# Two-layer streaming encoder: the scaling and adding of all tiles behind each sub-layer put on VectorE

**Profile.** The page is one execution under the profiler, slowest core; times in us unless marked ns, Lnnn a source line. Parts: engine busy times, 40 slices in busy tenths (PEclk is TensorE's granted clock), DMA queues, the critical chain, the costliest instruction groups (busy, mean ns, idle before and its releaser), DMA issues.

```text
span 1097.2 us, 20376 instructions
## 1 busy us (share of the span) xinstructions
PE 1074.0 (98%) x7343; PEld 1043.8 (95%) x7343; DVE 677.2 (62%) x1232; ACT 534.6 (49%) x930; POOL 253.0 (23%) x384
## 2 busy tenths in 40 slices
PE   9999999999999999999989999899999999999998
PEld 8789989999999999999989888899999999999997
DVE  5876547777777753335874655577777777433364
ACT  5365454555555543334654444545555555433353
POOL 5500135222333311003300102432223333100020
PEclk9999999999999999999998999999999999999999
DMA  9623342555555555544544343455555555555431
GB/s 237 179 69 89 114 135 70 161 165 159 152 145 146 149 154 155 150 144 130 142 128 116 96 115 107 124 97 164 161 166 145 149 152 153 148 150 148 152 115 49
DMA packets 281575, 150.39 MB, mean 137 GB/s; under 512 B 5561, under 2 KB 278145, under 8 KB 281521
## 3 DMA queue, kind: packets, MB, share of 16 engines
q1 hardware_dynamic: 278832, 144.20, 46.7%
q0 software_dynamic: 2544, 5.40, 1.7%
q10 hardware_dynamic: 144, 0.05, 0.0%
HBM read 145.54 MB, written 4.08 MB: 136 GB/s over the span
## 4 chain that ended last, share of the span: by engine, by line
PE 92%; DVE 5%; ACT 1%; issue 1%; DMA 1%; POOL 0%; SPq 0%; ACTq 0%; DVEq 0%
PE bank L670 27%; PE bank L672 26%; PE bank L671 26%; PE bank L694 2%; PE bank L697 1%; DVE wl L1466 1%; DVE hL L1470 1%; PE bank L712 1%; PE bank L1046 1%; DVE xT L1500 1%; PE bank L734 1%; DVE hidden_lo L1929 1%; PE bank L720 1%; PE bank L937 1%; DMA xtok<-in_x_sample 1%
## 5 line engine op out<-in xcount | busy, mean ns | idle before, releaser
L1466 DVE TENSOR_TENSOR wl<-raw,wh 128x1024 fp32r<-128x1024 f32 x270 | 333.7, 1236 | 252.6 <-ACT wh L1169 250.7
L670 PE MATMUL bank<-hH,wh 128*128 128x320 f32 x1280 | 400.5, 313 | 1.1 <-DVE mix L1515 1.0
L672 PE MATMUL bank<-hH,wl 128*128 128x320 f32 x1280 | 396.5, 310 | 0.0
L671 PE MATMUL bank<-hL,wh 128*128 128x320 f32 x1280 | 396.5, 310 | 0.0
L1169 ACT ACTIVATE wh<-raw 128x1024 fp32r<-128x1024 f32 x270 | 284.4, 1055 | 194.8 <-PE bank L672 179.1
L670 PEld LDWEIGHTS bank<-hH,wh 128*128 128x128 f32 x1280 | 241.4, 189 | 5.1 <-issue 3.3
L671 PEld LDWEIGHTS bank<-hL,wh 128*128 128x128 f32 x1280 | 241.4, 189 | 0.0
L672 PEld LDWEIGHTS bank<-hH,wl 128*128 128x128 f32 x1280 | 241.3, 189 | 0.0
L670 PE MATMUL bank<-hidden_hi,wh 128*128 128x320 f32 x720 | 223.4, 310 | 0.5 <-ACT mix L1360 0.5
L672 PE MATMUL bank<-hidden_hi,wl 128*128 128x320 f32 x720 | 222.5, 309 | 0.0
L671 PE MATMUL bank<-hidden_lo,wh 128*128 128x320 f32 x720 | 222.5, 309 | 0.0
(11 more groups left out here) (371 smaller groups left out, 1056.7 us busy)
## 6 DMA issues: line engine op xcount, KB each, us to landing
raw<-in_w_ffn_up SPq DMA_DIRECT2D x128, 512.0 KB, 4.1
raw<-in_w_ffn_down SPq DMA_DIRECT2D x64, 512.0 KB, 4.0
raw<-in_w_rec_in SPq DMA_DIRECT2D x24, 512.0 KB, 3.9
raw<-in_w_att_in SPq DMA_DIRECT2D x18, 512.0 KB, 5.0
raw<-in_w_ple_gate SPq DMA_DIRECT2D x16, 512.0 KB, 4.0
raw<-in_w_att_out SPq DMA_DIRECT2D x8, 512.0 KB, 3.7
raw<-in_w_rec_out SPq DMA_DIRECT2D x8, 512.0 KB, 4.0
raw<-in_w_ple SPq DMA_DIRECT2D x4, 512.0 KB, 3.5
```

What stands on the lines that cost most here:

```text
L670: mmul(out, a, rh[:, k, :], start=first, stop=False)
L671: mmul(out, a, rl[:, k, :], start=False, stop=False)
L672: m = mmul(out, b, rh[:, k, :], start=False, stop=last)
L1466: V.tensor_tensor(wl[:, u % R, :], raw[:, u % R, :], wh[:, u % R, :].bitcast(F32), ALU.subtract).then_inc(lo_ready, 1)
```

**Starting point.**

| what | value |
|---|---|
| median of 3 runs | 1099.4 us |
| the profiled execution | 1098.94 us, its span 1097.2 us |
| TensorE busy | 1074.0 us (98%) |
| VectorE busy | 677.2 us (62%) |
| ScalarE busy | 534.6 us (49%) |
| GpSimd busy | 253.0 us (23%) |
| granted TensorE clock, mean | 0.995 |
| split of a weight unit on VectorE (L1466), 270 times | 1236 ns each |

**Computes.**

```python
for i in range(DEPTH):                                   # 2
    h = rmsnorm(x, prm['ln_mix_pre'][i])
    ...                                                  # mix = attention (layer 0) or mLSTM (layer 1), with w_out
    x = x + rmsnorm(mix, prm['ln_mix_post'][i])          # "mixpost"
    f, cs = conv_ffn(rmsnorm(x, prm['ln_ffn_pre'][i]), ...)
    x = x + rmsnorm(f, prm['ln_ffn_post'][i])            # "ffnpost"
    x = x + jax.nn.sigmoid(x @ prm['w_ple_gate'][i]) * (pe[i] @ prm['w_ple'][i])

def rmsnorm(x, g):
    xf = x.astype(jnp.float32)
    y = xf * lax.rsqrt(jnp.mean(xf * xf, axis=-1, keepdims=True) + EPS)
    return (y * g.astype(jnp.float32)).astype(x.dtype)
```

**Change tried.** GpSimd no longer scales and adds tiles 2, 4 and 6; VectorE does all eight in order. The second spreading on TensorE, ScalarE's copy of it and the buffer `rstd2` are gone. In VectorE's chain each tile's low part now comes right after the next tile's product and sum, and the weight splits between the tiles stand at other places: behind the mixer after the last tile but ahead of the last low part, behind the FFN after tiles three and six, each behind the low part of the tile before. GpSimd still adds the squares behind the mixer.

```diff
-POOL_TILES = [2, 4, 6]
-VECTOR_TILES = [j for j in range(KT) if j not in POOL_TILES]
...
-            name, mine = ("x_pool", POOL_TILES) if j in POOL_TILES else ("x_vector", VECTOR_TILES)
-            eng.wait_ge(sem(name), len(mine) * (NORMS[stage] // 2) + mine.index(j) + 1)
+            eng.wait_ge(sem("x_vector"), KT * (NORMS[stage] // 2) + j + 1)
...
-            def post_pool(stage):
-
-                inverse_rms(stage)
-                pool.wait_ge(sem("rms_copied"), NORMS[stage] // 2 + 1)
-                for i, j in enumerate(POOL_TILES):
-                    k = len(POOL_TILES) * (NORMS[stage] // 2) + i + 1
-                    g.tensor_tensor(mix[:, j, :], mix[:, j, :], rstd2[:], ALU.mult).then_inc(sem("post_pool"), 1)
-                    pool.wait_ge(sem("post_pool"), k)
-                    g.tensor_tensor(xT[:, j, :], xT[:, j, :], mix[:, j, :], ALU.add).then_inc(sem("x_pool"), 1)
...
-                post_pool(f"mixpost{l}")
+                inverse_rms(f"mixpost{l}")
...
-                post_pool(f"ffnpost{l}")
+                inverse_rms(f"ffnpost{l}")
...
-            def spread_post(stage):
-
-                spread_rms(stage)
-                spread_rms(stage, 7, "rms_again")
...
-                spread_post(f"mixpost{l}")
+                spread_rms(f"mixpost{l}")
...
-                        spread_post(f"ffnpost{l}")
+                        spread_rms(f"ffnpost{l}")
...
-            def rms_for_pool(stage):
-
-                act.wait_ge(sem("rms_again"), NORMS[stage] // 2 + 1)
-                A(rstd2[:], bank[7][:, 0:T], ACT.Copy).then_inc(sem("rms_copied"), 1)
...
-                k0 = len(VECTOR_TILES) * (NORMS[stage] // 2)
-                lows = 0
-                for i, j in enumerate(VECTOR_TILES):
+                k0 = KT * (NORMS[stage] // 2)
+                for j in range(KT):
                     V.tensor_tensor(mix[:, j, :], mix[:, j, :], bank[5][:, 0:T], ALU.mult).then_inc(sem("post_vector"), 1)
-                    dve.wait_ge(sem("post_vector"), k0 + i + 1)
+                    dve.wait_ge(sem("post_vector"), k0 + j + 1)
                     V.tensor_tensor(xT[:, j, :], xT[:, j, :], mix[:, j, :], ALU.add).then_inc(sem("x_vector"), 1)
-                    if i + 1 in between:
-                        lo(between[i + 1])
-                    while i and lows < j:
-                        low(lows)
-                        lows += 1
+                    if j:
+                        low(j - 1)
+                    if j + 1 in between:
+                        lo(between[j + 1])
                 low(7)
...
-                postnorm(f"mixpost{l}", lambda j: prenorm_lo(f"ffnpre{l}", l, j, 80), {3: UNITS[f"out{l}"] + 7 + R})
+                postnorm(f"mixpost{l}", lambda j: prenorm_lo(f"ffnpre{l}", l, j, 80), {8: UNITS[f"out{l}"] + 7 + R})
...
-                postnorm(f"ffnpost{l}", x_lo, {0: u + 1, 2: u + 2, 4: u + 3})
+                postnorm(f"ffnpost{l}", x_lo, {0: u + 1, 3: u + 2, 6: u + 3})
```

More of the change, by code:

```diff
@@ L287, in encoder_step @@
         rstd = sb("rstd", [P, T])
-        rstd2 = sb("rstd2", [P, T])
         PC = sb("PC", [P, 2, P])
@@ L714, in stats, with spread_rms @@
                 m.then_inc(sem("sq_sum"), 1)
-            def spread_rms(stage, b=5, signal="rms_rows"):
+            def spread_rms(stage):
                 for t, (t0, n) in enumerate(TOK):
                     pe.wait_ge(sem("diag"), 3 * NORMS[stage] + t + 1)
-                    m = mmul(bank[b][:, t0:t0 + n], ones[:], diag[:, t, P - n:P], start=True, stop=True)
-                m.then_inc(sem(signal), 1)
-            def spread_post(stage):
-                spread_rms(stage)
-                spread_rms(stage, 7, "rms_again")
+                    m = mmul(bank[5][:, t0:t0 + n], ones[:], diag[:, t, P - n:P], start=True, stop=True)
+                m.then_inc(sem("rms_rows"), 1)
             def rms_at(stage, at):
@@ L1169, in hi, with prenorm @@
                 A(wh[:, u % R, :], raw[:, u % R, :], ACT.Copy).then_inc(hi_ready, 1)
-            def prenorm(l, j, col, between=None):
+            def prenorm(l, j, col):
                 A(hH[:, j, :], xT[:, j, :], ACT.Copy, scale=NC[:, l, col + j:col + j + 1]).then_inc(sem("h_hi"), 1)
-                if between:
-                    between()
                 A(sqb[:, j, :], xT[:, j, :], ACT.Square).then_inc(sem("sq"), 1)
-            def rms_for_pool(stage):
-                act.wait_ge(sem("rms_again"), NORMS[stage] // 2 + 1)
-                A(rstd2[:], bank[7][:, 0:T], ACT.Copy).then_inc(sem("rms_copied"), 1)
             def tok_copy(name, i):
@@ L1373, in _ @@
                     x_added(act, f"mixpost{l}", j)
-                    prenorm(l, j, 80, (lambda: rms_for_pool(f"mixpost{l}")) if j == 0 else None)
+                    prenorm(l, j, 80)
                 act.wait_ge(sem("scratch_out"), l + 1)
@@ L1422, in _ @@
                     ple_copy(i)
-                rms_for_pool(f"ffnpost{l}")
                 ple_copy(3)
```

**Effect.** Change in run time: -0.25%.

The changed kernel takes 1096.46 us (median of 11 runs, 1095.81 to 1097.8), the kernel before 1099.53 us beside it (11 runs, 1097.87 to 1100.41). The medians differ by 3.1 us. The ratio is 0.9975, which is 2.7 us less, and its 95% interval, 0.9966 to 0.9985, is 1.6 to 3.7 us less. The profiled execution took 1096.24 us, its span is 1094.5 us (1097.2 before).

A forecast was written before the change was run, and what follows sets the result against it. TensorE, busy for 98% of the span, was taken to bound the kernel. Gains of 1.1 + 1.1 us behind the mixers and 0.8 behind the FFNs, 3.0 in all, gave 1096.4 us, range 1094.0 to 1099.4.

The forecast's parts named there:

- the pace: Behind the mixers, VectorE was estimated to take 1.8 us a tile, with GpSimd's sums of squares running beside it.
- the step from it to the gain: Behind each mixer, the last low part with its weight split would be ready about 1.1 us sooner, saving that much.
- a net 0.4 us each: Behind each FFN, spreading and waits saved, less the new gate-split wait, would gain about 0.4 us, 0.8 together.
- 0.63 us of spreading: Behind each FFN, dropping the second spreading of row factors, half of twelve passes taking 1.26 us, would save 0.63 us.
- up to 0.9 us of waits: Behind each FFN, TensorE's waits for low parts from VectorE would shrink, saving up to 0.9 us.
- a new wait of about 1.2 us: Behind each FFN, TensorE would wait about 1.2 us for the third gate unit's split, moved later.
- The sum: Over both layers, 1.1 + 1.1 us behind the mixers and 0.8 behind the FFNs: 3.0 us less.
- The feared way to a slower kernel: VectorE slips behind FFNs and mixers, each place losing half to one microsecond: 1102 us; slower by over 0.2%, chance 0.09.

**Why the prediction came out where it did.**

**The main cause.** Behind each mixer the kernel gained 0.6 us because VectorE took three more tiles at no cost, since GpSimd's scaling and adding had slowed it by about as much as the three tiles take, and because the low parts then reach TensorE one at a time. Behind each FFN it gained 0.3 us because the second spreading of the row factors and its copy are gone. With TensorE's waits elsewhere filled in both kernels, so that the profiled executions have a mean granted clock of 1.000, these four places became shorter by 1.85 us and the medians by 2.4 us (1096.34 to 1093.96 us). The unfilled pair differ by 3.1 us, with 1.6 to 3.7 as the interval. Its two traces hold another 1.38 us in a stretch of layer 1 that the change doesn't touch, and there it was TensorE's clock.

**Behind the mixers: the pace was right, the step from it to the gain was not.** The forecast was 1.1 us for each mixer, because the last low part would be ready that much sooner. It was ready 0.1 us sooner, and 0.6 us came all the same, mostly in another way (from VectorE's first product to TensorE's next sums of squares 16.1 us before, 15.5 after). The first product on VectorE, TensorE's three matmuls on the last low part and its sums of squares, before:

```profile
160.99 0.49 DVE L1498 TENSOR_TENSOR mix<-mix,bank 128x320 f32<-128x320 f32 x1 [0.58 <-PE bank L720]
...
176.66 0.60 PE L697 MATMUL bank<-hL,wh 128*128 128x320 f32 x3
177.11 1.39 PE L712 MATMUL bank<-ones,sqb 128*128 128x1 f32 x12
```

and after:

```profile
161.45 0.49 DVE L1470 TENSOR_TENSOR mix<-mix,bank 128x320 f32<-128x320 f32 x1 [0.95 <-PE bank L706]
...
176.45 0.71 PE L683 MATMUL bank<-hL,wh 128*128 128x320 f32 x3
177.00 1.39 PE L698 MATMUL bank<-ones,sqb 128*128 128x1 f32 x12
```

VectorE's last low part ended at 176.04 us before and at 176.39 after, so 15.05 and 14.94 us behind the first product; behind the second mixer it is 15.07 and 14.92. The pace of 1.8 us a tile was sized well, 1.82 measured. But it holds for all six tiles from the third on. GpSimd's first sum of squares had begun by the second tile's low part, in the row of VectorE behind the second mixer of the changed kernel:

```profile
704.87 1.17 DVE L1443 SCALAR_TENSOR_TENSOR hL<-xT,NC,hH 128x320 fp32r<-128x320 f32 x1
```

With 2.32 us ahead of these six tiles and 1.67 us behind them, the forecast's own 1.8 us a tile gives 14.79 us, only 0.26 us sooner. The 1.1 us come out only if two of the six tiles go at 1.4 us (an estimate from the same rows).

The other 0.5 us had no term in the forecast. Before the change the last three low parts came straight behind each other, TensorE was behind with them, and it began its matmuls on the last one 0.62 us after that was ready. Now it begins them 0.06 us after. From the last low part to the sums of squares it takes 0.6 us in place of 1.1.

Other kernels tell the two parts apart. VectorE's chain follows GpSimd's load: 16.06 us with GpSimd given six idle operations of the old size, 14.94 with its sums of squares alone, 12.33 with these cut to one token. By these the slower operations cost VectorE about 5.5 us behind a mixer before the change and 2.6 after (an estimate: the 12.33 us less three pairs of product and sum of 0.92 us is what five tiles would take undisturbed), so 2.9 us fewer, against 2.8 us for the three tiles more. With the second spreading and copy put back the stretch stays at 15.52 us, so that they cost nothing here. The 0.6 us at the end are the same in the kernel with GpSimd kept busy, so that part is the order of the low parts and not GpSimd's load. Whether the new order would have brought it with GpSimd still scaling three tiles isn't shown: no run has that.

In the trace of the changed kernel the first mixer gained only 0.21 us. The spreading there ran at the lower of TensorE's two levels: six passes took 1.25 us and VectorE's first product began 1.29 us after the spreading's start, where it was 0.92 us before. With the wait ahead of it filled the six passes took 0.88 us, and the gain was 0.64 us.

**Behind the FFNs: near the forecast, from terms that were all larger.** Forecast was a net 0.4 us each: 0.63 us of spreading and up to 0.9 us of waits gained, a new wait of about 1.2 us for the moved split of the third gate unit (these three give 0.33). Measured was 0.29 us. The spreading took 0.68 us less. The waits for low parts, 0.9 us, are gone and the new one is 1.6 us; with the slower matmuls beside a wait, from start to start, the old ones cost 1.46 us and the new one 1.85. With the spreading and copy put back these stretches grew by 0.68 us, to 22.25 us, more than the 21.86 before: moving the tiles and the split alone cost 0.4 us here. With the split a tile earlier they fell to 21.07 us; the wait for it was then 0.3 us, and another 0.6 us were spent on a low part.

**The sum.** 3.0 us were forecast from the four places. In the unfilled traces they give 1.4 us, in the filled pair 1.85. That the median came within 0.1 us of the forecast 1096.4 us was in part luck: the places gave about half of the sum, and TensorE's clock, for which the sum had no term, added 1.38 us in the traces. After waits of 1.37 and 1.81 us near 572 and 574 us TensorE ran matmuls of 320 columns at 1.2 GHz: 19 of them before the change, 12 after, each starting 0.267 us after the last in place of 0.147. The two products just ahead of them were slower too. The mean granted clock from 570 to 590 us is 0.83 before and 0.91 after. The row of the kernel before:

```profile
576.78 0.47 PE L671 MATMUL bank<-hL,wh 128*128 128x320 f32 x1
```

and its counterpart in the changed kernel, still at the upper level:

```profile
575.88 0.31 PE L657 MATMUL bank<-hL,wh 128*128 128x320 f32 x1
```

The stretch of layer 1 from the first FFN to the second mixer took 170.82 us before and 169.44 after, and in four variants of the changed kernel that are identical there 169.43, 169.44, 170.50 and 170.89. With the waits filled it takes 167.88 and 167.86 us. The Trainium skill, "TensorE: Matmul & The Clock Gate", "What's actually happening", says that the gate's count does not start anew with the kernel, so that the moment of a transition varies; the unequal 19 and 12 matmuls agree. Whether in many runs the changed kernel leaves the lower clock sooner on average isn't settled: the filled medians differ by 2.4 us, the unfilled by 3.1, and the intervals overlap. The mean granted clock over whole executions points that way, 0.9936 and 0.9940 in two groups of 20 and 15 runs of the kernel before and 0.9945 in 11 of the changed one, but these are of different groups of runs, and one run's clock is known only to 0.001, about 1 us.

**The feared way to a slower kernel** (VectorE over 2.1 us a tile behind the mixers, the gate split late behind the FFNs) came in part. Behind the FFNs it came as described: VectorE waits 1.58 us for ScalarE's first high part and only then gets to the gate split, as the row of its first low part behind the second FFN shows, and TensorE waits 1.6 us for that split. Behind the mixers the tiles stayed at 1.82 us.

```profile
1055.60 0.49 DVE L1900 TENSOR_TENSOR hidden_lo<-xT,hidden_hi 128x320 fp32r<-128x320 f32 x1 [1.58 <-ACT hidden_hi L1393]
```

With GpSimd kept busy both happened, at 2.17 us a tile under the sums of squares and a wait of 2.7 us for the split, and the kernel took 1103.57 us.

**Which operations slow each other.** The product that reads its factor from PSUM took 0.47 to 0.49 us throughout. The low part and the sum, which read two operands from SBUF, took up to 1.17 and 0.74 us beside GpSimd in the changed kernel, for 0.54 and 0.49 alone; a sum before the change took up to 0.96. The Trainium skill, "SBUF — State Buffer", "Who interferes with whom", says that a VectorE instruction with two SBUF inputs contends with a GpSimd instruction that reads SBUF, and that one with at most one SBUF input, outside the 2-port performance modes, does not. The trace agrees on both.

**What to carry to other kernels.**

Work handed to GpSimd beside a busy VectorE is not free: price it at what it adds to VectorE's operations with two SBUF inputs, here about 0.6 us on a low part of 0.54 us, and put it where VectorE reads PSUM or rests. When a chain of tiles moves onto one engine, follow the low-priority work placed between the tiles too; a weight split moved behind one more tile and two low parts made a wait of 1.6 us. When the difference is a few tenths of a per cent, compare stretches of the traces, also those without the edit, before the whole difference is put down to it.

**What was not expected of the hardware.**

TensorE fell to its lower clock after two waits of only 1.37 and 1.81 us, with three small transposes, 0.31 us together, between them, and filling these two, and one of 1.61 us behind the first mixer, with constant products gave the kernel before the change 1.8 us (1098.17 us beside it, 1096.34 filled): the stretch of layer 1 went from 170.82 to 167.88 us. VectorE spends the same 677.2 us with 24 more operations of about half a microsecond each. GpSimd is slowed less: one of its sums of squares takes 1.09 us beside a low part of VectorE, and 0.88 us beside a sum, which is what it takes while VectorE rests.
